# First feed-forward block: the last 14 of its 22 chunks as seven block products instead of eight

## The chip, the cores and the metric

The kernel runs on one core of a Trainium2 chip. The metric is the device time of one execution, in microseconds; of several executions the median counts. A profile of one execution was taken by the hardware profiler.

## The reference

One step of a decoder layer: two half-weight SwiGLU blocks ("first FFN" and "second FFN") around a mixer, for 512 prompt tokens and 8 sampled ones, 520 in all.

```
def half_ffn(x, g, w_gate, w_up, w_down):
    h = rmsnorm(x, g)
    return x + 0.5 * ((jax.nn.silu(h @ w_gate) * (h @ w_up)) @ w_down)
...
xp = half_ffn(xp, norm_ffn1[l], ffn1_w_gate[l], ffn1_w_up[l], ffn1_w_down[l])
...
mp, rc, rs, rw, rv = mixer_prompt(rmsnorm(xp, norm_mix[l]), *mw)
...
xp = half_ffn(xp, norm_ffn2[l], ffn2_w_gate[l], ffn2_w_up[l], ffn2_w_down[l])
```

The model width is 1024 (8 blocks of 128), the hidden width of an FFN 2816 (22 chunks of 128). The mixer begins with one projection of the normed x by `w_mix_in`. One more output, `win_kv_sample`, is the 8 window buffers of 512 rows moved up by one row: 4 MB that are copied from DRAM to DRAM.

## The kernel before

All values are float32, and a product is made of three matmuls: each operand is split into a high part (rounded to the type that TensorE multiplies) and a low remainder, and hi by hi, hi by lo and lo by hi are added in PSUM. The token axis of 520 is always two halves of 260, since a PSUM bank takes no more.

**Classic units.** A unit is 128 columns of a weight against all eight blocks of x: 8 x 3 x 2 = 48 matmuls of 128x128 by 128x260. A load of SyncE (SP) brings two units' weights, 1 MB, into one of two tiles `raw`. ScalarE (ACT) writes the high part into one of four slots of `whi` (`hi`, L904), GpSimd (POOL) the low part into `wlo` (`lo`, L744), TensorE (PE) runs the unit (L2134) into one of four accumulators, VectorE (DVE) empties it. Two chunks are four units: gate, gate, up, up. DVE scales them by the norm's reciprocal root (L1404), ACT applies silu, DVE multiplies (L1408), ACT and DVE split the result into `hh` and `hl` (L1008, L1411). PE waits in a unit for its `lo` and for the accumulator of four units ago; `hi(u + 4)` waits until PE has finished unit u.

**First FFN before.** 12 chunks in classic units (24), 8 down units of 12 chunks each, then 10 chunks (20 units) and 8 down units of 10. A down unit adds its result, halved, to x (`xT`, L1418) and, in the second set, DVE prepares the mixer's norm from the new x block (`prep`: L1341, L1345, L1352) and ACT its high part (L927). The loop is `ffn` on each engine.

**Second FFN before.** It uses seven block products instead of eight: two chunks are the 2 x 2 x 2 block problem (gate and up) x (two halves of the model width) x (two token halves). With four sums of weight quarters (S1 to S4) and three sums of token blocks, seven products named g1, S2, g2, S3, S1, u2, S4 of 24 matmuls each (L2481) replace 8 x 24. The 22 chunks run in phases of 8, 8 and 6; a phase is its groups of seven products and then four pairs of down units (L2504). Weights come through a ring of six slots in the `raw` tiles, 512 KB a load; ACT splits high (L1211), DVE low (L1836). POOL builds the sums in DRAM by its own DMAs, 512 KB each: per slice of two chunks four copies and four accumulating ones. They are issued from `sums_step` (copies L802, accumulates L808), one and a half steps per classic unit from the first FFN to the mixer's input units. A round of eight steps begins with a wait for all copies and accumulates so far. PE makes the token sums' first use wait at the ScalarE step L1263, where the second FFN begins.

**SP's order.** SP issues loads in program order: constants (with `cs`, the rotation table), the first FFN's loads, then the DRAM-to-DRAM copy of the window rows (L601), a 16 KB copy (L602), and the loads of `w_mix_in` (first two as two halves each, L616, the others L618).

## Time and profile before

| | |
|---|---|
| median of 3 runs | 1370.82 us (1370.68 to 1373.19) |
| the profiled execution | 1373.05 us |
| its span, first to last instruction | 1371.2 us |
| PE busy | 1336.0 us, 97% of the span, 11340 matmuls |
| DVE, ACT, POOL busy | 725.3, 568.7, 457.7 us (53, 41, 33%) |
| DMA packets | 215.45 MB, 157 GB/s over the span |

The first FFN runs from about 163 to 541 us of the span, the mixer to about 1000, the second FFN from there to 1357. Busy shares are means over stages with different limits; what a stage waits for is read from that stage.

### The profile page before, as it was taken

The numbers are of one execution on the slowest core, as the hardware profiler recorded it, in microseconds if no ns is written. First come the engines' busy times: TensorE is split into PE (matmuls) and PEld (weight loads), VectorE is DVE, ScalarE is ACT, GpSimd is POOL, SyncE is SP. The second block draws the span as 40 slices with busy tenths as digits, with TensorE's granted clock in tenths as the row PEclk, the third lists the DMA queues.
The fourth block names the chain that finished last, engine by engine and source line by source line (L and its number), as shares of the span: only waits on it lengthen the run. The fifth ranks groups of instructions, "written<-read, shape, count | busy, mean of one in ns | idle before, by whom it ended". The sixth has DMA issues, their size and how long they took to land.

```text
span 1371.2 us, 26793 instructions
## 1 busy us (share of the span) xinstructions
PE 1336.0 (97%) x11340; PEld 1280.0 (93%) x11340; DVE 725.3 (53%) x1121; ACT 568.7 (41%) x891; POOL 457.7 (33%) x305
## 2 busy tenths in 40 slices
PE   5999999999999999999999999999999999999998
PEld 5999899999999999999865569999999999999997
DVE  4777333340023266746667752222797746764763
ACT  5767622231122321222467754333555413442444
POOL 4430365575466544653035435444300000000000
PEclk9999999999999999999999999999999999999999
DMA  8631177897788754984444343323445534652521
GB/s 298 226 123 62 55 234 210 228 254 166 168 227 224 191 200 153 216 186 117 140 156 176 133 139 93 93 92 108 154 124 167 172 119 130 198 159 88 177 70 63
DMA packets 164183, 215.45 MB, mean 157 GB/s; under 512 B 7206, under 2 KB 153354, under 8 KB 161860
## 3 DMA queue, kind: packets, MB, share of 16 engines
q1 hardware_dynamic: 131852, 134.48, 31.3%
q0 software_dynamic: 32016, 79.70, 21.9%
q8 instruction: 62, 1.02, 0.3%
q14 instruction: 21, 0.17, 0.0%
q10 hardware_dynamic: 232, 0.09, 0.0%
HBM read 210.49 MB, written 54.09 MB: 193 GB/s over the span
## 4 chain that ended last, share of the span: by engine, by line
PE 90%; DVE 3%; ACT 3%; DMA 1%; POOL 1%; issue 1%; SPq 0%; ACTq 0%; DVEq 0%
PE bank L2134 50%; PE bank L2481 15%; PE bank L2504 9%; PE bank L2071 6%; PE bank L1996 4%; DMA w<-w_cmpv 1%; PE bank L2260 1%; POOL sm L848 1%; PE bank L2287 1%; ACT sm L1092 1%; PE bank L2333 1%; ACT XT1h L947 0%; PE bank L2318 0%; ACT XT0h L947 0%; DVE kt L1642 0%
## 5 line engine op out<-in xcount | busy, mean ns | idle before, releaser
L744 POOL TENSOR_TENSOR wlo<-raw,whi 128x1024 fp32r<-128x1024 f32 (+3 forms) x121 | 295.2, 2441 | 346.7 <-ACT whi L904 342.1
L904 ACT ACTIVATE whi<-raw 128x1024 fp32r<-128x1024 f32 (+3 forms) x122 | 127.3, 1046 | 409.9 <-PE bank L2134 403.8
L2134 PE MATMUL bank<-xh,whi 128*128 128x260 f32 x1312 | 265.7, 284 | 0.4 <-DVE vcS L1321 0.4
L2134 PE MATMUL bank<-xh,wlo 128*128 128x260 f32 x1312 | 264.8, 284 | 0.0
L2134 PE MATMUL bank<-xl,whi 128*128 128x260 f32 x1312 | 264.4, 283 | 0.0
L2134 PEld LDWEIGHTS bank<-xh,whi 128*128 128x128 f32 x1312 | 203.1, 189 | 1.1 <-DVE vcS L1321 0.5
L2134 PEld LDWEIGHTS bank<-xh,wlo 128*128 128x128 f32 x1312 | 202.7, 189 | 0.0
L2134 PEld LDWEIGHTS bank<-xl,whi 128*128 128x128 f32 x1312 | 202.2, 189 | 0.0
L1211 ACT ACTIVATE whi<-raw 128x1024 fp32r<-128x1024 f32 (+1 forms) x101 | 101.3, 1033 | 75.9 <-PE bank L2504 56.9
L1836 DVE TENSOR_TENSOR wlo<-raw,whi 128x1024 fp32r<-128x1024 f32 (+1 forms) x101 | 120.1, 1198 | 22.3 <-ACT whi L1211 22.3
L1404 DVE TENSOR_TENSOR tmp<-bank,rr 128x520 f32<-128x520 f32 x44 | 30.8, 700 | 148.5 <-PE bank L2134 148.4
L2481 PE MATMUL bank<-th,whi 128*128 128x260 f32 x264 | 74.6, 282 | 0.0
L2481 PE MATMUL bank<-tl,whi 128*128 128x260 f32 x264 | 74.4, 282 | 0.0
L2481 PE MATMUL bank<-th,wlo 128*128 128x260 f32 x264 | 74.4, 282 | 0.0
L2504 PE MATMUL bank<-h2h,whi 128*128 128x260 f32 x352 | 71.0, 283 | 0.0
L2134 PE MATMUL bank<-hl,whi 128*128 128x260 f32 x352 | 70.9, 283 | 0.0
L2504 PE MATMUL bank<-h2h,wlo 128*128 128x260 f32 x352 | 70.9, 283 | 0.0
L2134 PE MATMUL bank<-hh,wlo 128*128 128x260 f32 x352 | 70.8, 282 | 0.0
L2504 PE MATMUL bank<-h2l,whi 128*128 128x260 f32 x352 | 70.8, 282 | 0.0
L2134 PE MATMUL bank<-hh,whi 128*128 128x260 f32 x352 | 70.7, 282 | 0.0
L1314 DVE TENSOR_TENSOR XT0l<-bank,XT0h 64x512 fp32r<-64x512 f32 x64 | 44.1, 689 | 26.2 <-ACT XT0h L947 25.4
L848 POOL TENSOR_SCALAR sm<-sm,fct 128x512 f32<-128x512 f32 (+3 forms) x32 | 38.7, 1219 | 48.7 <-DVE fct L1677 48.4
(424 smaller groups left out, 3081.9 us busy)
## 6 DMA issues: line engine op xcount, KB each, us to landing
raw<-weight_sum SPq DMA_DIRECT2D x44, 512.0 KB, 3.9
raw<-w_mix_in SPq DMA_DIRECT2D x17, 1024.0 KB, 5.4
weight_sum<-ffn_w_up POOLq DMA_DIRECT2D x33, 512.0 KB, 8.0
weight_sum<-ffn_w_gate POOLq DMA_DIRECT2D x33, 512.0 KB, 5.2
raw<-ffn_w_gate SPq DMA_DIRECT2D x11, 1024.0 KB, 6.5
raw<-ffn_w_up SPq DMA_DIRECT2D x11, 1024.0 KB, 7.5
weight_sum<-weight_sum POOLq DMA_DIRECT2D x22, 512.0 KB, 7.8
raw<-ffn_w_gate SPq DMA_DIRECT2D x22, 512.0 KB, 4.1
```

The lines of the kernel that those rows point to most:

```text
L744: pool.tensor_tensor(tile(wlo, w, k, u), raw_tile(u), tile(whi, w, k, u).bitcast(F32), ALU.subtract)\
L848: pool.tensor_scalar(v, v, fct[:, 0, i:i + 1], None, ALU.mult).then_inc(big_p, 1)
L904: act.activation(dst, src, ACT.Copy).then_inc(hi_done, 1)
L1211: act.activation(split6(whi, n, k), raw6(n, k).rearrange("p k (e n) -> p e k n", e=2), ACT.Copy).then_inc(hi6_done, 1)
L1314: ins = tt(dst, src, hi_.bitcast(F32), ALU.subtract)
L1404: tt(two(dst[:, :]), acc(g), two(rr[:, :]), ALU.mult).then_inc(acc_free, 1)
L1836: tt(split6(wlo, n, k), raw6(n, k).rearrange("p k (e n) -> p e k n", e=2), split6(whi, n, k).bitcast(F32), ALU.subtract)\
L1996: return pe.transpose(dst, src, ident[0:n, 0:n])
L2071: ins = pe.matmul(hid, w[:, kk, j, :], x[kk][b % 2][:, s, r:r + NCMP, :].rearrange("p c g -> p (c g)"), start=(s + r + n == 0), stop=(s == ...
L2134: ins = pe.matmul(acc(g)[:, h, :], w[:, u % WS, c, :], x[:, h * HT:(h + 1) * HT], start=(c == 0 and n == 0), stop=(c == k - 1 and n == 2))
L2481: ins = pe.matmul(bank[:, k0 + e, 0:HT], weight6(w, n, e, k), x[:, k, :], start=(open_ and k == 0 and m == 0), stop=(k == 3 and m == 2), s ...
L2504: ins = pe.matmul(bank[:, k0 + 2 * e + h, 0:HT], weight6(w, n, e, k), x[:, c, h * HT:(h + 1) * HT], start=(c == 0 and m == 0), stop=(q == ...
```

## The change

The first FFN becomes 8 chunks in classic units (16), 8 down units of those 8 chunks, and then 14 chunks in seven products, in phases of 8 and 6 chunks, with the second FFN's code made general in a stage number `st` (0: first FFN, 1: second).

What moves with it:

- **Token sums.** Stage 0 needs sums of token blocks too. DVE makes them (`token_sums(0)`, `token_sums(1)`) from x after the last classic up unit and ahead of emptying the classic down units; ACT rounds them (`turned_sums`).
- **Weight sums.** A second set, for the first FFN (7 slices, 28 copies and 28 accumulates): 16 steps in the opening, behind four blocks of compressed rows, then two per classic unit. The second FFN's sums are issued in the down phases of stage 0 (two per down load), in the mixer's input units (one each) and later mixer units (two each).
- **SP.** `cs` and, behind it, the copy of the window rows and the mixer's first loads come after the ring of stage 0, whose slots lie in the same `raw` tiles; SP first waits for the ring's last low split (`lo6_wait`).
- **Down units of stage 0.** The result is scaled by -0.5 over the norm's root into `gd` and added to x in a second DVE operation; in the last phase `prep` for the mixer's norm follows each.
- Tiles: `s1`, `s2`, `s3` are reused in place of `nu`, and `gs` is 520 wide; `down_ev` counts once per down unit.

The core of the diff:

```diff
+PHASES = ((8, 6), (8, 8, 6))
+ST_FIRST = (F1_FIRST, 0)
...
@@ SP
             for t, n in ((cmask, "c_cmask"), (tri, "c_tri"), (valid, "c_valid"), (mcs, "c_mcs"), (e16, "c_e16"),
-                         (e8, "c_e8"), (cs, "c_cs")):
+                         (e8, "c_e8")):
...
-            ffn_loads(L_F1, kview(a["ffn1_w_gate"][0]), kview(a["ffn1_w_up"][0]), a["ffn1_w_down"][0])
+            first_loads(kview(gate_[0]), kview(up_[0]), down_[0])
...
+            stage_loads(0)
+            lo6_wait(sp, 0, N1 - 1)
+            sp.wait_ge(h_ready, H0[1])
+            sp.dma_start(cs[:], a["c_cs"]).then_inc(const_loaded, 16)
             sp.dma_start(a["win_kv_sample"][0, :, 0:SEQ - 1], a["state_win_kv"][0, :, 1:SEQ]).then_inc(win_s, 16)
...
@@ POOL
+            for k in range(12, 16):
+                pool.wait_ge(hid_done, k)
+                sums_steps(0, 4)
+            for u in range(U_F1, U_M1):
                 lo(u)
-                for _ in range(0 if U_M1 - 9 <= u < U_M1 else 2 if u % 2 else 1):
-                    sums_step(step)
-                    step += 1
+                sums_steps(0, 2)
+            for ph in range(len(PHASES[0])):
+                for dp in range(DC // 2):
+                    for q in range(2):
+                        lo6_wait(pool, 0, down_at(0, ph, dp, q))
+                        if ph == 0 or dp < 2:
+                            sums_steps(1, 2)
+            for u in range(U_M1, U_M3 - 1):
+                lo(u)
+                sums_steps(1, 1)
...
@@ ACT
+            first_part()
+            for d in range(DC):
+                if d < 4:
+                    hi(U_M1 - 4 + d)
+                if d == 1:
+                    turned_sums(0)
+                if d == 2:
+                    turned_sums(1)
+                if d in (1, 2):
+                    hi6(0, d - 1)
+                if d >= 5:
+                    act.wait_ge(acc_free, group(U_M1 - DC + d) + 1)
+                    hi6(0, d - 3)
...
@@ DVE
+            def token_sums(k):
+                for c in range(4):
+                    t = tmp[7][:, 0:HT]
+                    ms.wait()
+                    if k == 0:
+                        ms.did(ts(t, xT[:, c, high], gain(c), None, ALU.mult))
+                        ms.wait()
+                        ms.did(stt(u1f[:, c, :], xT[:, c, low], gain(c), t, ALU.mult, ALU.subtract))
+                        ms.wait()
+                        ins = stt(u2f[:, c, :], xT[:, c + 4, high], gain(c + 4), u1f[:, c, :], ALU.mult, ALU.add)
...
+            first_part()
+            token_sums(0)
+            token_sums(1)
+            ms.did(ts(nrr[:, :], rr[:, :], -0.5, None, ALU.mult))
+            for d in range(DC):
+                g = group(U_M1 - DC + d)
+                dve.wait_ge(grp_done, g + 1)
+                stt(two(xT[:, d, :]), acc(g), 0.5, two(xT[:, d, :]), ALU.mult, ALU.add).then_inc(acc_free, 1)
+                if d in (2, 3, 5, 6):
+                    lo6(0, d - (2 if d < 4 else 3))
+            for ph in range(2):
+                for gr in range(groups(0, ph)):
+                    seven(0, ph, gr)
+                down_part(0, ph, prep if ph == 1 else None)
...
@@ PE
-            ffn(U_F1, 0, 0, last_compressed)
+            first_part(last_compressed)
+            pe.wait_ge(x2_done, 6)
+            for ph in range(2):
+                for gr in range(groups(0, ph)):
+                    for name in products(0, ph, gr):
+                        product(0, ph, gr, name)
+                for dp in range(DC // 2):
+                    down_pair(0, ph, dp)
```

How instructions move, at the places where the stages meet (rows in program order; in brackets the counters an instruction waits for).

DVE at the end of a classic part, before: the last up unit, then at once the first down unit's residual (`xT<-bank,xT`).

```order
L1408 TENSOR_TENSOR tmp_61<-tmp_58,tmp_59 128x520
L1411 ISA
L1411 TENSOR_TENSOR hl<-tmp_61,hh 128x520
L1399 REGISTER_ALU
L1399 COMPARE_AND_BRANCH
L1418 SCALAR_TENSOR_TENSOR xT<-bank,xT 128x520
L1341 TENSOR_TENSOR tmp_64<-xT 128x520
L1352 SCALAR_TENSOR_TENSOR xl<-xT,gn_73,xh 128x520
```

The same place now: the end of `token_sums(1)` (tiles `u4f`, `xlf`), its two splits and the scaled root `nrr`, and only then the residuals.

```order
L1504 TENSOR_SCALAR tmp_64<-xT,gn_73 128x260 [waits m_step]
L1505 SCALAR_TENSOR_TENSOR u4f<-xT,gn_73,u2h 128x260
L1507 SCALAR_TENSOR_TENSOR xlf<-xT,gn_73,tmp_64 128x260 [waits m_step]
L1508 TENSOR_TENSOR u4f<-u4f,u2l 128x260
L1519 TENSOR_TENSOR xl<-xlf,xh 128x4x260 [waits ffn_x_done]
L1520 TENSOR_TENSOR u4l<-u4f,u4h 128x1040
L1631 TENSOR_SCALAR nrr<-rr 128x520
L1635 SCALAR_TENSOR_TENSOR xT<-bank,xT 128x520 [waits grp_done] x3
L1526 TENSOR_TENSOR wlo<-raw_53,whi 128x2x512 [waits ring_hi]
L1635 SCALAR_TENSOR_TENSOR xT<-bank,xT 128x520 [waits grp_done]
```

ACT over the same down units now; `whi<-raw 128x1024` are the classic splits, `128x2x512` the ring's.

```order
L955 ACTIVATE whi<-raw_53 128x1024 [waits grp_done,raw0_loaded]
L955 ACTIVATE whi<-raw_53 128x1024 [waits grp_done]
L1104 ACTIVATE u1h<-u1f 128x1040 [waits ffn_x_done]
L1106 ACTIVATE u2h<-u2f 128x1040
L1062 ACTIVATE whi<-raw_53 128x2x512 [waits ring0_loaded]
L955 ACTIVATE whi<-raw_54 128x1024 [waits grp_done,raw1_loaded]
L1104 ACTIVATE xh<-xlf 128x4x260 [waits ffn_x_done]
L1106 ACTIVATE u4h<-u4f 128x1040
L1062 ACTIVATE whi<-raw_54 128x2x512 [waits ring1_loaded]
L955 ACTIVATE whi<-raw_54 128x1024 [waits grp_done]
L1062 ACTIVATE whi<-raw_53 128x1024 [waits grp_done,ring2_loaded,acc_free]
```

Twenty-eight DVE operations of the token sums with their four splits now stand between the last up unit and the first residual, and on ACT the four copies of the token sums stand between the splits of the classic down units.

SP where the first FFN's loads end, before and now (`128x8x128` are halves of the mixer's first loads).

```order
L590 DMA raw_54<-ffn_w_down 128x10x256 [waits lo_done]
L601 DMA win_kv_sample<-state_win_kv 8x8x16352
L602 DMA conv_sample<-state_conv 8x512
L616 DMA raw_53<-w_mix_in 128x8x128 [waits lo_done]
L616 DMA raw_54<-w_mix_in 128x8x128 [waits lo_done]
```

```order
L630 DMA raw_54<-ffn_w_down 128x2x256 [waits ring_lo]
L655 DMA cs<-c_cs 128x1040 [waits h_ready,ring_lo]
L657 DMA win_kv_sample<-state_win_kv 8x8x16352
L658 DMA conv_sample<-state_conv 8x512
L672 DMA raw_53<-w_mix_in 128x8x128 [waits lo_done]
L672 DMA raw_54<-w_mix_in 128x8x128 [waits lo_done]
```

The window copy stood behind the last classic loads, two loads ahead of the mixer's weights; now it stands behind the wait for the ring's last low split (`ring_lo`), with `cs` in front of it.

POOL at the end of the classic part now; `wlo<-raw` are the low splits, the others weight sums.

```order
L776 TENSOR_TENSOR wlo<-raw_53,whi 128x1024 [waits hi_done]
L802 DMA weight_sum_4<-ffn_w_gate 512x256
L807 DMA weight_sum_4<-weight_sum_2 512x256 [waits weight_sums_added,weight_sums_copied]
L776 TENSOR_TENSOR wlo<-raw_53,whi 128x1024 [waits hi_done]
L807 DMA weight_sum_2<-weight_sum_1 512x256
L807 DMA weight_sum_1<-ffn_w_up 512x256
L776 TENSOR_TENSOR wlo<-raw_54,whi 128x1024 [waits hi_done]
L807 DMA weight_sum_3<-ffn_w_up 512x256
L807 DMA weight_sum_4<-weight_sum_2 512x256 [waits weight_sums_added,weight_sums_copied]
L776 TENSOR_TENSOR wlo<-raw_54,whi 128x1024 [waits hi_done]
L807 DMA weight_sum_2<-weight_sum_1 512x256
L807 DMA weight_sum_4<-weight_sum_2 512x256 [waits weight_sums_added,weight_sums_copied]
L776 TENSOR_TENSOR wlo<-raw_53,whi 128x1024 [waits hi_done] x2
```

Three of the accumulates wait for all earlier sums there, the last two within two units, and the splits behind them wait with them.

## Rows read from the trace of the kernel before

**Rows 1.** Head of the page: busy us (share of span) xinstructions, and the chain's shares.

```profile
PE 1336.0 (97%) x11340; PEld 1280.0 (93%) x11340; DVE 725.3 (53%) x1121; ACT 568.7 (41%) x891; POOL 457.7 (33%) x305
...
PE 90%; DVE 3%; ACT 3%; DMA 1%; POOL 1%; issue 1%; SPq 0%; ACTq 0%; DVEq 0%
```

**Rows 2.** Waits of PE, whole execution: for whom, us in total, times, longest.

```profile
PE bank L2481 <- ACT s L1263: 3.0, 1, 3.0
```

**Rows 3.** Stretches of the first FFN: from:to length, busy per engine (count), clock, DMA, GB/s.

```profile
165.00:277.00 112.00, 112.00 (x935) 112.00 (x934) 35.05 (x39) 32.14 (x39) 70.26 (x48) 1.00 0.82 226
277.00:300.00 23.00, 23.00 (x194) 23.00 (x192) 9.71 (x9) 7.80 (x9) 18.06 (x11) 1.00 1.07 270
```

**Rows 4.** L744 from 400, L1951 from 1140: min/median/max ns, first and last start.

```profile
L744 POOL TENSOR_TENSOR wlo<-raw,whi x11: 2397/2399/2654, 398.1 to 455.7; 128x1024 fp32r<-128x1024 f32 x11
...
L1951 DVE TENSOR_TENSOR nu<-s,bank x4: 695/696/697, 1150.2 to 1210.5; 128x520 f32<-128x520 f32 x4
```

**Rows 5.** Stretches of the second FFN, columns as in rows 3.

```profile
1110.00:1170.00 60.00, 60.00 (x503) 60.00 (x502) 35.99 (x42) 20.26 (x23) 0.00 (x0) 1.00 0.43 126
```

**Rows 6.** Page, costliest groups: line engine op, shapes xcount | busy, mean ns | idle before.

```profile
L904 ACT ACTIVATE whi<-raw 128x1024 fp32r<-128x1024 f32 (+3 forms) x122 | 127.3, 1046 | 409.9 <-PE bank L2134 403.8
...
L1836 DVE TENSOR_TENSOR wlo<-raw,whi 128x1024 fp32r<-128x1024 f32 (+1 forms) x101 | 120.1, 1198 | 22.3 <-ACT whi L1211 22.3
```

**Rows 7.** Groups by shape, DVE, whole execution; columns as in rows 6.

```profile
L1862 DVE TENSOR_TENSOR b1l<-b1f,b1h 128x260 fp32r<-128x260 f32 x4 | 1.7, 429 | 2.2 <-ACT t1h L1232 2.2
```

**Rows 8.** Groups by shape, DVE, 500 to 545 (last down units of the first FFN).

```profile
L1345 DVE TENSOR_TENSOR tmp<-tmp,tmp 128x520 f32<-128x520 f32 x7 | 19.1, 2722 | 0.2
L1418 DVE SCALAR_TENSOR_TENSOR xT<-bank,xT 128x520 f32<-128x520 f32 x6 | 4.2, 700 | 11.8 <-PE bank L2134 11.8
```

**Rows 9.** Groups by shape, POOL, 343 to 456.

```profile
L744 POOL TENSOR_TENSOR wlo<-raw,whi 128x1024 fp32r<-128x1024 f32 x19 | 47.8, 2516 | 42.3 <-ACT whi L904 42.3
L808 POOL DMA_DIRECT2D weight_sum<-ffn_w_up x7 | 8.3, 1296 | 0.0
L802 POOL DMA_DIRECT2D weight_sum<-ffn_w_gate x9 | 5.7, 634 | 0.0
```

**Rows 10.** Page, DMA issues: out<-in engine op xcount, KB each, median us to landing.

```profile
weight_sum<-weight_sum POOLq DMA_DIRECT2D x22, 512.0 KB, 7.8
```

**Rows 11.** SP's issues L601 and L616, columns as in rows 4; landing.

```profile
L601 SPq DMA_DIRECT2D win_kv_sample<-state_win_kv x1: 855/855/855, 488.2 to 488.2; - x1
...
L616 SPq DMA_DIRECT2D raw<-w_mix_in x4: 368/482/7817, 502.2 to 517.0; - x4
...
DMA to landing us min/median/max: 3.8/8.6/14.2
```

**Rows 12.** DMA views, 492 to 513 (40 slices) and 496 to 500.

```profile
GB/s 376 1132 128 4 4 0 997 0 0 0 623 374 0 0 0 748 249 0 0 374 498 132 4 12 881 424 156 43 0 872 125 0 0 623 249 125 5 3 129 321
DMA packets 1380, 5.04 MB, mean 240 GB/s; under 512 B 38, under 2 KB 1307, under 8 KB 1314
...
DMA packets 8, 0.52 MB, mean 131 GB/s; under 512 B 0, under 2 KB 0, under 8 KB 0
```

**Rows 13.** Second FFN's last down phase, 1322 to 1358: L1836 on DVE, L2504's last matmul form.

```profile
L1836 DVE TENSOR_TENSOR wlo<-raw,whi x4: 682/954/1225, 1327.2 to 1336.3; 128x1024 fp32r<-128x1024 f32 x2, 128x512 fp32r<-128x512 f32 x2
...
L2504 PE MATMUL bank<-h2h,wlo x96: 278/282/291, 1323.0 to 1357.0; 128*128 128x260 f32 x96
```

**Rows 14.** Stretch behind the wait of rows 2, columns as in rows 3.

```profile
1034.00:1038.00 4.00, 4.00 (x23) 4.00 (x23) 3.65 (x5) 1.97 (x3) 0.00 (x0) 0.57 0.64 174
```

**Rows 15.** A stretch of the opening, columns as in rows 3.

```profile
120.00:140.00 20.00, 19.24 (x166) 18.72 (x164) 14.91 (x24) 14.42 (x24) 0.00 (x0) 1.00 0.00 1
```

**Rows 16.** Waits of POOL, 165 to 545, columns as in rows 2.

```profile
POOL wlo L744 <- ACT whi L904: 139.6, 55, 5.2
POOL weight_sum L808 <- DMA weight_sum<-ffn_w_gate: 13.7, 5, 4.7
```

**Rows 17.** Page, DMA queue of SP: packets, MB, share of 16 engines' span.

```profile
q1 hardware_dynamic: 131852, 134.48, 31.3%
```

More of the change, by code:

```diff
@@ L167, in ring_k, with groups, special, products @@
-def ring_k(n):
-    for ph in range(3):
-        r = n - f2_base(ph) - 7 * F2_GROUPS[ph]
+ST_G0 = (group(U_M1 - 1) + 1, U_F2 + OFF_M)
+ST_FIRST = (F1_FIRST, 0)
+H0 = (F1_FIRST, DFC)
+S0 = (0, 7)
+SLICES = tuple((DFC - c) // 2 for c in ST_FIRST)
+LAST_CLASSIC = (U_M1 - 4, U_F2 - 4)
+def groups(st, ph):
+    return PHASES[st][ph] // 2
+def special(st, ph, gr):
+    return (st, ph, gr) == (1, 0, 0)
+def products(st, ph, gr):
+    return FIRST_PRODUCTS if special(st, ph, gr) else PRODUCTS
+def load_at(st, ph, gr, name):
+    return st_base(st, ph) + 7 * gr + products(st, ph, gr).index(name)
@@ new lines, in down_at, with group_at, emptied_at, down_emptied @@
+def down_at(st, ph, dp, q):
+    return st_base(st, ph) + 7 * groups(st, ph) + 2 * dp + q
+ST_LOADS = (st_base(0, len(PHASES[0])), st_base(1, len(PHASES[1])))
+def group_at(st, ph, gr):
+    return sum(k // 2 for k in PHASES[st][:ph]) + gr
+def emptied_at(st, ph, gr, name):
+    order = FIRST_EMPTIED if special(st, ph, gr) else EMPTIED
+    return ST_G0[st] + st_base(st, ph) + 7 * gr + order.index(name) + 1
+def down_emptied(st, ph, d):
+    return ST_G0[st] + st_base(st, ph) + 7 * groups(st, ph) + d + 1
@@ L1983, in _ @@
+                down_part(1, ph, last_sum if ph == 2 else None)
             last_sum(DC - 1)
@@ L2511, in _ @@
             for ph in range(3):
-                for gr in range(F2_GROUPS[ph]):
-                    for name in products(ph, gr):
-                        product(ph, gr, name)
+                for gr in range(groups(1, ph)):
+                    for name in products(1, ph, gr):
+                        product(1, ph, gr, name)
                         if name == "S1" and (ph, gr) == (0, 0):
```

803 lines of the change are left out of this document (410 added, 393 removed).

## Prediction

> **What bounds the kernel now.** I read the page first: TensorE is busy 97% of the span and carries 90% of the chain that ended last [rows 1]. Then its waits: the list for the whole execution holds only short ones outside the opening, and the longest of those, 3.0 us, stands where the second FFN enters its seven products [rows 2]. In the first FFN it waits for nothing: 112.00 of 112.00 and 23.00 of 23.00 us busy [rows 3]. So less TensorE work there is less time, one for one, provided nothing new makes it wait. The change has to be weighed at its two seams (classic units into seven products, seven products into the mixer) and in the transfers.
>
> **Part 1, fewer matmuls.** A classic unit takes 5.76 us (eleven weight splits, 398.1 to 455.7), so two chunks, four units, take 23.0. In the second FFN a group of seven products takes 20.1 us (1150.2 to 1210.5 for three) [rows 4]. Seven groups are converted: 7 x 2.94 = **-20.6 us**. Down units keep their matmul count. Inside such groups and in the down units between them TensorE is busy 60.00 of 60.00 us [rows 5], with the same per-product work on VectorE and ScalarE, so I cost the steady stretches at nothing; their cover is that VectorE is busy 36 of 60 there.
>
> **Part 2, seam one.** Today VectorE empties each classic down unit as it ends. Now it first makes the token sums, since they read x before the residual is added: 12 small operations, two long, 16 small, two long, one more, and only then the first down unit's residual. There are four accumulators, so the fifth down unit waits for that one. Clock from the end of the last up unit: TensorE can go on until 4 x 5.76 = 23.0. On ScalarE the first turned sums stand behind a weight split that waits for the second down unit: 11.5 + 1.05 + two copies of 1.05 [rows 6] = 14.7. VectorE then needs two splits of 1.2 [rows 6] (17.1) and 16 operations of 0.43 [rows 7] (24.0), ScalarE two copies (26.1), VectorE two splits, one operation (0.43 again) and the residual of 0.70 [rows 8] (29.6). The least stall is 29.6 - 23.0 = 6.6 us. To that comes GpSimd: beside its weight splits, VectorE's operations with two SBUF inputs took 2.72 us where the one with a PSUM input took 0.70 [rows 8]. GpSimd's split takes 2.5 us [rows 9], and its last weight-sum steps wait twice for an accumulate, 7.8 us to landing [rows 10], which pushes three splits into about 20 to 29 on this clock, onto the 16 operations and what follows. None held gives 6.6, all three 14.1; I take two, **+11.5 us**.
>
> **Part 3, seam two.** The 4 MB copy of the window rows and the first loads of the mixer weights now wait until the ring's last split, because the ring lives in the same raw tiles. Today the copy is issued at 488.2 and the first mixer load at 502.2 [rows 11], far ahead of the first FFN's end at 541. The copy is slow by itself: in the rate by slices it shows as eight bursts, the first near 492.5, the last near 510 [rows 12], and a quiet 4 us holds eight packets with 0.52 MB [rows 12], so eight packets of 65 KB run side by side and eight such waves take some 20 us, to 512.5. The first mixer load, two transfers queued behind it on SP 0.4 us apart, was complete when the later one landed, 14.2 us after its issue [rows 11]: at 516.8, 4.3 after the copy. The quickest of the next load's took 3.8 [rows 11]. When does the copy start now? The second FFN's last phase has the same form: its last ring split starts at 1336.3, is done at 1337.0, and its last matmul starts at 1357.0 [rows 13], so 20 us ahead; the norm's work on two blocks now stands between, two operations more of 0.70, so 18.6. The constant load in front costs as much as a load of that size, about 4: the copy runs from 14.6 before TensorE's end to 5.4 after it, the first mixer load is complete at 9.7, and a split on ScalarE (1.05) and one on GpSimd (2.5) make 13.2. TensorE has nothing else to do: **+13 us**. Ends: 10.5 if the constants cost nothing, 15 if the last split comes 2 us later, and zero if the loads are not held (first rival).
>
> **The clock.** After the 3 us wait of today the granted clock was 0.57 over the next 4 us, 1.00 in the stretches of rows 3 and 5 [rows 14]: 0.43 x 4 = 1.7 us lost, most of that time at 1.2 GHz instead of 2.4. Two stalls: **+3.4 us**, 1.7 if one passes without it, 5 if a longer idle costs more.
>
> **Part 4, weight sums and transfers.** The first 16 steps of the new sums lie in the opening, where the DMA share is 0.00 and GpSimd idle [rows 15]: nothing. After that it is eight steps per four units instead of six. GpSimd per four units: four splits 10.1, four accumulates 5.2 and four copies 2.5 to issue [rows 9], and a wait of up to 4.7 for the last copy [rows 16]: 22.5 of 23.0, so it just keeps up. Transfers: the share was 0.82 in this part [rows 3]; two loads of 1 MB per four units at 3.2 us per MB (429 us for 134 MB [rows 17]) are 0.29 of it, so the sums are 0.53 and become 0.71: in all 1.00. In 277 to 300 the share was 1.07 and TensorE had no gap [rows 3]. I take nothing, with up to 8 us as the other end. The second FFN's sums move into the first FFN's down phases, the mixer's input units and its later units; GpSimd has no splits in the ring's time, and all are done before they are loaded. Nothing. GpSimd's and SP's other rows keep their order.
>
> **Sum.** -20.6 + 11.5 + 13.0 + 3.4 = **+7.3 us**. It is made against the profiled execution, 1373.05 us (span 1371.2), which is 2.2 above the median of 1370.82; so about **1378 us** as a median. With its own ends (6.6 to 14.1, 10.5 to 15, 1.7 to 5) this case runs from 1369 to 1384. About 0.2%, 2.7 us, is what a measurement of this kernel can tell from no change.
>
> **Rivals.** *The copy does not hold the mixer loads* (faster): their packets flow beside the copy's, and land some 13 us after issue at worst, ahead of need. For it: 1307 packets under 2 KB passed between the copy's waves [rows 12]. Against: the loads were complete only after the last wave [rows 11, 12]. Then seam two is free: -20.6 + 11.5 + 1.7 = -7.4, 1363.5 us. Between lies a shorter copy: at 3.2 us per MB, SP's mean [rows 17], its 4.19 MB would take 13.4 us instead of 20, and the sum would be +0.7, 1371.5, no change. By the Trainium skill (DMA: Bandwidth & Descriptors, Anatomy of one DMA) a transfer takes about 2 us plus its bytes at 436 GB/s, which for this copy is 11.6 us as an estimate, and the sum by it -1.1 us. The eight waves of rows 12 speak against it here, so I follow the rows.
>
> *VectorE slips through at seam one*: GpSimd's splits fall outside the sums, and both seams cost their least: -20.6 + 6.6 + 10.5 + 1.7 = -1.8, 1369, no change. For it: GpSimd's three late splits need only come 5 us later. It decides if all of them start behind the second turned sums.
>
> *The first part becomes transfer-bound* (slower still): with the share at 1.00 each round of sums runs over, GpSimd's wait grows, its splits come late, and the ring's first sum load waits for all sums. 2 us per round over four rounds is 8: 1386. Against it: GpSimd idled 139.6 us in front of its splits in the first FFN [rows 16]. By the Trainium skill (DMA: Bandwidth & Descriptors, Queues, rings and completion order) an engine takes turns between queues that have work, so that weight loads would keep at least half of it; the raw loads' landings seen here neither show nor deny it.
>
> **How the numbers follow.** Forecast 0.55; copy not holding 0.17; a shorter copy or VectorE slipping through 0.14; transfer-bound 0.10; 0.04 for a change that gains more, with both seams short. Forecast and transfer-bound lie above 1373.5: slower 0.65. No change 0.14 and a small part of the forecast's lower end: 0.15. Faster 0.20. The range of 1363 to 1388 takes in the first rival and the transfer-bound case.
>
> **What would show it.** Right: a TensorE wait of 6 to 14 us on the residual of the first down unit, four units after the last classic up unit; a second of 10 to 15 us at the first mixer unit, on GpSimd's split, behind a raw load that landed late; granted clock near half just behind each; groups of seven at 20.1 us in the first FFN; VectorE operations of 2.7 us inside the token sums. Wrong: no wait at the first mixer unit, the mixer load landing before the stage's end; or waits on weight splits within the classic units, or on the ring's loads.

## The result, and the profile after

The change makes the kernel slower: median 1449.53 us (1444.45 to 1455.57, 4 runs) beside 1370.95 us for the kernel before in the same comparison, a ratio of 1.057 with an interval of 1.053 to 1.062. The forecast was 1378 us (1363 to 1388): right in sign, wrong by 72 us. The profiled execution took 1455.57 us, its span is 1453.8, so 82.6 us more than the span of before, and the account below is made between these two spans.

The stages, read from TensorE's first and last matmul of each (us; the last column is the best variant found, told further down):

| stage | before | change | variant |
|---|---|---|---|
| classic units of the first FFN (24, now 16) | 139.6 | 103.2 | 93.6 |
| their 8 down units | 68.9 | 77.9 | 46.2 |
| before: 2nd classic part and its downs; now seven products and theirs | 172.9 | 222.0 | 222.0 |
| seam into the mixer | 0.1 | 13.8 | 0.1 |
| mixer, input units and attention | 273.4 | 275.3 | 273.5 |
| mixer, later units | 142.8 | 188.5 | 142.7 |

The first FFN went from 381.4 to 403.1 (+21.7), the seam costs 13.7, attention 1.9, the later mixer units **45.7**: 83.0, less 0.3 in the rest. More than half of the loss stands in a stage that the forecast left at nothing.

Head of the page of the changed kernel (columns as in [rows 1]), then the chain's shares:

```profile
PE 1342.2 (92%) x11172; PEld 1283.4 (88%) x11172; DVE 832.0 (57%) x1264; ACT 593.9 (41%) x931; POOL 398.9 (27%) x325
...
PE 68%; DMA 11%; POOL 10%; DVE 5%; ACT 3%; issue 3%; SPq 0%; ACTq 0%; DVEq 0%; POOLq 0%
```

TensorE has 168 matmuls fewer and is busy 6 us longer. Its share of the chain fell from 90% to 68%; DMA and GpSimd, 1% each before [rows 1], are 21%. Before, the longest wait behind the opening was 3.0 us [rows 2]; TensorE's waits over the whole execution now begin so:

```profile
PE bank L2260 <- POOL wlo L776: 50.6, 10, 13.5
PE bank L2260 <- DVE xT L1635: 15.8, 1, 15.8
PE bank L2260 <- DVE h2l L1486: 9.9, 2, 8.5
```

The second is seam one, forecast at 11.5; the first holds seam two (13.5), the waits of the later mixer units (31.4) and those of the classic units (5.7). Stretches of the changed kernel (columns as in [rows 3]):

```profile
165.00:255.00 90.00, 84.27 (x670) 83.51 (x669) 30.32 (x24) 19.00 (x25) 58.90 (x45) 0.96 1.00 239
255.00:300.00 45.00, 33.92 (x255) 33.20 (x254) 26.68 (x36) 12.00 (x14) 18.66 (x13) 0.85 0.91 211
300.00:360.00 60.00, 45.41 (x355) 45.44 (x356) 33.34 (x32) 14.95 (x16) 8.10 (x4) 0.86 0.49 139
360.00:420.00 60.00, 60.00 (x502) 60.00 (x501) 45.53 (x55) 28.87 (x37) 2.56 (x4) 1.00 0.61 185
895.00:1000.00 105.00, 75.71 (x541) 74.70 (x540) 21.94 (x25) 27.38 (x36) 52.04 (x45) 0.82 0.94 220
```

The groups of seven run as forecast, 60.00 of 60.00 (fourth row, as [rows 5]). In the classic part the DMA share is 1.00, as forecast, but TensorE no longer fills its time; in the later mixer units the share is 0.94. (The share adds up the time of all packets over 16 engines; it was read at 1.07 in [rows 3] and at 1.20 in 584 to 588 of the change, so 1.00 is no ceiling.) The kernel before, in its later mixer units:

```profile
820.00:940.00 120.00, 120.00 (x988) 119.80 (x987) 32.99 (x42) 44.26 (x57) 53.75 (x28) 0.99 0.31 95
```

What GpSimd does there now (its waits, 895 to 1010):

```profile
POOL weight_sum L807 <- DMA weight_sum<-ffn_w_gate: 44.3, 4, 11.5
POOL weight_sum L807 <- DMA weight_sum<-ffn_w_up: 11.9, 1, 11.9
POOL weight_sum L807 <- DMA weight_sum<-weight_sum: 5.4, 1, 5.4
```

These waits for earlier sums to land add up to 61.6 us in a stretch of 115, up to 11.9 us at a time where [rows 16] had 4.7. The split of the next unit is behind them in program order, and TensorE waits for the split: 31.4 of the 50.6 us above lie in this stretch, and the clock, 0.82 over it, takes most of what is left of the 45.7. Two starts of a round of eight steps, in GpSimd's timeline (start, duration, engine, instruction; in brackets the idle time before):

```profile
927.99 1.05 POOL L807 DMA_DIRECT2D weight_sum<-weight_sum  x1 [11.54 <-DMA weight_sum<-ffn_w_gate]
...
953.16 1.04 POOL L807 DMA_DIRECT2D weight_sum<-weight_sum  x1 [11.26 <-DMA weight_sum<-ffn_w_gate]
```

The round takes 25.2 us, 11.3 of them a wait for its last copy. Of the four units whose splits lie in it, two have weights of 128x512 and are half as long: the 32 units of this stage took 142.8 us before, 17.9 for four. So TensorE is done with a round's units well before GpSimd is done with the round.

In the classic part the same (waits of GpSimd, 165 to 345), and the DMA view of 200 to 260 (queue: packets, MB, share of 16 engines):

```profile
POOL weight_sum L807 <- DMA weight_sum<-ffn_w_gate: 24.8, 4, 8.7
POOL weight_sum L802 <- issue: 14.0, 2, 7.5
POOL weight_sum L807 <- DMA weight_sum<-weight_sum: 9.0, 1, 9.0
```

```profile
q0 software_dynamic: 6790, 10.32, 79.2%
q1 hardware_dynamic: 4436, 4.48, 22.1%
...
raw<-ffn_w_up SPq DMA_DIRECT2D x2, 1024.0 KB, 12.3
```

GpSimd's queue (q0) takes 79% of the 16 engines, SP's loads 22%, and the loads of `ffn_w_up`, 1 MB each, land after 12.3 us. (The 14.0 us under "issue" are two gaps in front of a copy for which the profile shows no cause.) The kernel before, in the same window, had 31.7% for SP's loads, which landed after 6.4 us, and for the sums:

```profile
q0 software_dynamic: 4723, 7.42, 55.9%
```

The late loads reach TensorE at the classic down units. Waits of ScalarE there (255 to 300):

```profile
ACT whi L955 <- DMA raw<-ffn_w_down: 8.8, 1, 8.8
```

ScalarE, in order, waits 8.8 us for a late down load, until 267.1, and behind it stands a copy of a hidden chunk (`h2h`). VectorE's split of that chunk, `h2l`, follows, and beside it run two splits of GpSimd:

```profile
268.83 6.42 DVE L1486 TENSOR_TENSOR h2l<-tmp,h2h 128x520 f32 x1 [10.12 <-ACT h2h L1051]
```

```profile
267.55 2.74 POOL L776 TENSOR_TENSOR wlo<-raw,whi 128x1024 fp32r<-128x1024 f32 x1
...
271.16 3.51 POOL L776 TENSOR_TENSOR wlo<-raw,whi 128x1024 fp32r<-128x1024 f32 x1
```

The next `h2l` takes 0.70 us; this one takes 6.42 and ends 0.6 us behind the second split. So of TensorE's 8.5 us on `h2l`, ahead of seam one, about 2.8 are the late load's and 5.7 a VectorE operation held by GpSimd; the forecast has no such wait. Then seam one itself. First VectorE, then GpSimd around 298 (start, duration, engine, instruction):

```profile
297.69 7.92 DVE L1504 TENSOR_SCALAR tmp<-xT,gn 128x260 f32<-128x260 f32 x1
```

```profile
297.48 1.01 POOL L807 DMA_DIRECT2D weight_sum<-weight_sum  x1 [8.99 <-DMA weight_sum<-weight_sum]
298.14 7.30 POOL L776 TENSOR_TENSOR wlo<-raw,whi 128x1024 fp32r<-128x1024 f32 x3
```

GpSimd came out of a wait of 8.99 us with three splits due, did them back to back, and one VectorE operation of the token sums, 0.36 us elsewhere, took 7.92. The scaled root (`nrr`) behind it took 2.57 beside one more split, and 0.42 in E1 below. The mechanism is the forecast's (splits that stand on VectorE's operations); the sums' wait made it three at once. By the Trainium skill (SBUF — State Buffer, Who interferes with whom) VectorE in some of its modes and GpSimd hold one pair of SBUF ports exclusively, for a whole instruction; the trace agrees that an operation is held rather than slowed, and shows besides that it stayed out for three in a row.

Seam two is as forecast. SP's issues of the first mixer loads (columns as in [rows 11]):

```profile
L672 SPq DMA_DIRECT2D raw<-w_mix_in x4: 446/2210/20085, 545.5 to 569.1; - x4
...
  ACT whi L955: 14.2, 1
...
DMA to landing us min/median/max: 6.5/15.7/26.4
```

The copy was issued at 543.8, the first load, issued at 546.0, is complete 26.4 us later, at 572.4: 10.1 us behind TensorE's end at 562.3, where the forecast had 9.7. The clock behind the three waits of this part (columns as in [rows 3]):

```profile
272.00:282.00 10.00, 5.32 (x23) 5.02 (x24) 8.68 (x12) 1.70 (x2) 3.64 (x3) 0.50 1.19 246
...
576.00:580.00 4.00, 3.93 (x18) 3.94 (x19) 3.93 (x4) 0.41 (x1) 2.98 (x3) 0.50 0.45 131
```

```profile
314.00:320.00 6.00, 5.41 (x25) 5.44 (x26) 4.54 (x6) 0.00 (x0) 0.00 (x0) 0.50 0.84 262
```

All of that time at 1.2 GHz: half of 5.3, of 6 (314.6 to 320.7) and of 4 us, so 2.7, 3.0 and 2.0 us lost.

### The profile page after: what moved, and what is told of

Its sections match the earlier page's. It is cut to its first block, busy times and chain, and to the rows that moved or that the text cites. A ratio compares the mean times of both kernels' runs of the same rounds, so it can differ in the third digit from the quotient of the medians.

```text
span 1453.8 us, 26586 instructions
## 1 busy us (share of the span) xinstructions
PE 1342.2 (92%) x11172; PEld 1283.4 (88%) x11172; DVE 832.0 (57%) x1264; ACT 593.9 (41%) x931; POOL 398.9 (27%) x325
## 4 chain that ended last, share of the span: by engine, by line
PE 68%; DMA 11%; POOL 10%; DVE 5%; ACT 3%; issue 3%; SPq 0%; ACTq 0%; DVEq 0%; POOLq 0%
PE bank L2311 24%; PE bank L2260 17%; PE bank L2334 12%; DMA weight_sum<-ffn_w_gate 6%; PE bank L2197 6%; POOL wlo L776 5%; PE bank L2122 4%; POOL weight_sum L807 3%; DMA raw<-w_mix_in 2%; PE bank L2447 1%; POOL weight_sum L802 1%; POOL sm L899 1%; PE bank L2474 1%; DMA raw<-ffn_w_down 1%; DMA weight_sum<-ffn_w_up 1%
## 5 line engine op out<-in xcount | busy, mean ns | idle before, releaser
L776 POOL TENSOR_TENSOR wlo<-raw,whi 128x1024 fp32r<-128x1024 f32 (+1 forms) x85 | 223.0, 2664 | 131.5 <-ACT whi L955 131.4
L1062 ACT ACTIVATE whi<-raw 128x1024 fp32r<-128x1024 f32 (+1 forms) x166 | 166.2, 1031 | 154.8 <-PE bank L2334 85.1
L2260 PE MATMUL bank<-xh,whi 128*128 128x260 f32 x864 | 182.3, 293 | 43.2 <-POOL wlo L776 42.8
L1526 DVE TENSOR_TENSOR wlo<-raw,whi 128x1024 fp32r<-128x1024 f32 (+1 forms) x166 | 196.7, 1194 | 37.5 <-ACT whi L1062 37.5
L955 ACT ACTIVATE whi<-raw 128x1024 fp32r<-128x1024 f32 (+1 forms) x86 | 83.0, 975 | 281.1 <-PE bank L2260 92.0
L2260 PE MATMUL bank<-xl,whi 128*128 128x260 f32 x864 | 179.5, 290 | 0.0
L2260 PE MATMUL bank<-xh,wlo 128*128 128x260 f32 x864 | 178.8, 289 | 0.0
L2260 PEld LDWEIGHTS bank<-xh,wlo 128*128 128x128 f32 x864 | 138.5, 196 | 0.0
L2334 PEld LDWEIGHTS bank<-h2l,whi 128*128 128x128 f32 x576 | 88.8, 188 | 0.0
L2334 PEld LDWEIGHTS bank<-h2h,wlo 128*128 128x128 f32 x576 | 88.8, 188 | 0.0
L2334 PEld LDWEIGHTS bank<-h2h,whi 128*128 128x128 f32 x576 | 88.6, 188 | 0.0
```

The source lines that it names most:

```text
L776: pool.tensor_tensor(tile(wlo, w, k, u), raw_tile(u), tile(whi, w, k, u).bitcast(F32), ALU.subtract)\
L955: act.activation(dst, src, ACT.Copy).then_inc(hi_done, 1)
L1062: act.activation(split6(st, whi, n, k), raw6(n, k).rearrange("p k (e n) -> p e k n", e=2), ACT.Copy).then_inc(hi6_done, 1)
L1526: tt(split6(st, wlo, n, k), raw6(n, k).rearrange("p k (e n) -> p e k n", e=2), split6(st, whi, n, k).bitcast(F32), ALU.subtract)\
L2260: ins = pe.matmul(acc(g)[:, h, :], w[:, u % WS, c, :], x[:, h * HT:(h + 1) * HT], start=(c == 0 and n == 0), stop=(c == k - 1 and n == 2))
L2334: ins = pe.matmul(bank[:, k0 + 2 * e + h, 0:HT], weight6(st, w, n, e, k), x[:, c, h * HT:(h + 1) * HT], start=(c == 0 and m == 0), stop=(q ...
```

## The experiments

The theory was that Part 4 of the prediction fell: two sum steps per unit ask more of the DMA engines than they have, loads and sums land late, and GpSimd's splits wait behind its sums. Rivals were that the two seams are most of the loss, that the sums' waits sit at a bad step of their round whatever the load is, and that GpSimd is short of time by itself. What each theory says of a run stands in the quoted text ahead of its result.

**E1: Sums out of the later mixer units.** They are issued one per two products in the first FFN and two per mixer input unit instead.

```diff
             for ph in range(len(PHASES[0])):
+                for k in range(7 * groups(0, ph)):
+                    if k % 2 == 0:
+                        lo6_wait(pool, 0, st_base(0, ph) + k)
+                        sums_steps(1, 1)
...
             for u in range(U_M1, U_M3 - 1):
                 lo(u)
-                sums_steps(1, 1)
+                sums_steps(1, 2)
...
                 lo(u)
-                if u >= U_M3 + 4:
-                    sums_steps(1, 2)
```

> The second FFN's 41 sum steps that lie in the mixer's later units go into the groups of seven products of the first FFN (one per two products, 24) and into the mixer's input units (two per unit instead of one); none is left in the later units. Theory A (sums beside classic units are what cost there): the later units take 143 us as before the change instead of 188.5, so the whole is 40 to 46 us shorter (about 1405), if the ring's groups stay at 20.1 us; if the input units, now at two per unit, lose time instead, by 5 to 10 us there. Theory B (the later units are slow for another reason, such as the order of loads on SP): no less than 180 us there and less than 10 us in all.

1417.24 us, 1.033 (1.029 to 1.037) of before. The later mixer units are back at 142.8, exactly as before the change. But the input units with the attention went from 275.3 to 289.9, more than the 5 to 10 us that the text allowed: the rate of two per unit had only been moved there. Its stretches (columns as in [rows 3]; 567 to 720 input units, 860 to 1000 later ones):

```profile
567.00:720.00 153.00, 141.34 (x1139) 138.39 (x1140) 117.99 (x139) 35.58 (x51) 84.48 (x62) 0.95 0.98 235
860.00:1000.00 140.00, 140.00 (x1159) 139.80 (x1159) 38.99 (x51) 49.74 (x63) 63.87 (x34) 0.99 0.30 92
```

In the change the input units, at one per unit, had a share of 0.78 and TensorE busy 142.46 of 144. So two steps per unit cost time in both places. By which way they do it in the input units was not followed: TensorE's longer waits there are 5.4 us on `scs` and 3.1 on `ui`, both VectorE's, and only 1.7 on splits.

**E2: Window copy behind the first two mixer loads.**

```diff
-            sp.dma_start(a["win_kv_sample"][0, :, 0:SEQ - 1], a["state_win_kv"][0, :, 1:SEQ]).then_inc(win_s, 16)
-            sp.dma_start(a["conv_sample"][0, :, 0, :], a["state_conv"][0, :, 1, :]).then_inc(out_s, 16)
...
                 n = L_M1 + k
+                if k == 2:
+                    sp.dma_start(a["win_kv_sample"][0, :, 0:SEQ - 1], a["state_win_kv"][0, :, 1:SEQ]).then_inc(win_s, 16)
+                    sp.dma_start(a["conv_sample"][0, :, 0, :], a["state_conv"][0, :, 1, :]).then_inc(out_s, 16)
```

> Only the place of the 4 MB window copy changes: SP issues the first two mixer loads ahead of it. Theory A (those loads are held behind the copy): the wait at the first mixer unit, 13.8 us with some 2 us at half clock behind it, is gone, 13 to 16 us less (about 1435). Theory B (the load is late because SP may issue it only after the ring's last split, copy or not): at most 4 us less.

1440.97 us, 1.050 (1.046 to 1.054): 8.6 us less than the change. The wait at the seam is gone (0.1 instead of 13.8), so the copy holds the loads; but the loads after the second now stand behind it, and the mixer's input and attention took 280.8 instead of 275.3. The other stages moved little (classic down units 75.4, later units 184.0).

**E3: First half of the token sums ahead of the classic units**, and the second half's rounding ahead of the weight split of the second down unit.

```diff
@@ DVE
-            first_part()
             token_sums(0)
+            first_part()
             token_sums(1)
...
@@ ACT
+            turned_sums(0)
             first_part()
             for d in range(DC):
+                if d == 1:
+                    turned_sums(1)
                 if d < 4:
                     hi(U_M1 - 4 + d)
-                if d == 1:
-                    turned_sums(0)
-                if d == 2:
-                    turned_sums(1)
```

> The first half of the token sums is made ahead of the classic part, the rounding of the second half stands ahead of the split of the second down unit. Theory A (the chain of VectorE and ScalarE operations in front of the first residual makes the wait of 16 us at the fifth down unit): that wait falls below 5 us, 12 to 18 us less with its clock (about 1433). Theory B (GpSimd's held splits and late loads set that time, whatever the chain's length): the wait stays above 10 us and less than 6 us are gained.

1433.53 us, 1.045 (1.040 to 1.050). The classic down units took 63.0 instead of 77.9. TensorE's waits in 160 to 345:

```profile
PE bank L2259 <- DVE h2l L1485: 8.5, 2, 7.1
```

The 15.8 us on the residual are gone, the wait on `h2l` is still there, with an operation of 5.99 us in it. That one is not seam one's.

**E4: Rounds shifted by one step**, so that their waits fall on other units at the same rate.

```diff
-                sums_steps(0, 4)
+                sums_steps(0, 4 if k < 15 else 5)
...
-                            sums_steps(1, 2)
+                            sums_steps(1, 3 if ph == dp == q == 0 else 2)
```

> One step more in the opening and one more at the first down load shift all later steps by one, so that a round's last copy is issued with its neighbour ahead of a split, and the wait for the round comes behind that split. Transfers are the same. Theory A (the DMA engines are full in the classic part and in the mixer's later units, so that the wait only moves): less than 12 us gained, later units above 175 us. Theory B (the wait in front of the split is what costs, the engines have room): classic part 99 to 93 us, later units 188 to below 160, 30 us or more in all (about 1415).

1446.67 us, 1.054 (1.051 to 1.057), 2.9 us less than the change, within the spread of the change's own runs (1444.45 to 1455.57); classic units 107.8 (worse), later mixer units 179.7 (better). Moving the wait by one step does not help; other places in the round were not tried.

**E5: Accumulates as plain copies**: the additions are left out; number, order, waits and bytes to write stay.

```diff
-                pool.dma_start(sums[st][k][:, columns(st, t)], src, accum_op=ALU.add).then_inc(sums_added, 16)
+                pool.dma_start(sums[st][k][:, columns(st, t)], src).then_inc(sums_added, 16)
```

> The accumulating transfers become plain copies: the additions are left out, so the weight sums are not the sums, while the number of transfers, their bytes to write, their issues and all waits stay. Theory A (the time the accumulating transfers take on the DMA engines is what fills them): the mixer's later units fall from 188.5 to 150 us or less, classic part and its down units from 181 to 165 or less, the whole by 45 us or more (about 1400); seam two keeps its 13.8 us. Theory B (the number of GpSimd's issues and waits is what costs): less than 15 us gained.

1399.24 us, 1.020 (1.017 to 1.023): 50 us of the loss gone without a step moved. Classic units 93.5, later mixer units 155.7. Its DMA view of 200 to 260:

```profile
q0 software_dynamic: 3015, 10.99, 49.0%
```

About the same megabytes of sums (10.99 beside 10.32) took 49.0% of 60 us of the 16 engines instead of 79.2%: 2.7 us per MB instead of 4.6. TensorE is busy 90.00 of 90.00 in 165 to 255, at a share of 0.80. GpSimd issues as many transfers in both. The packets differ, 3015 beside 6790, so what of the gain is the addition and what the smaller packets is not shown.

GpSimd's own work got shorter too: over the whole execution its splits fell from 223.0 to 188.2 us, and the issues of its sums, which overlap the splits in part, from 185 to 90. So the rival that GpSimd is short of time is not excluded by the total. A round of the later units parts the two (the round begins at 893.23; this is the start of the next):

```profile
912.57 0.63 POOL L807 DMA_DIRECT2D weight_sum<-weight_sum  x1 [6.68 <-DMA weight_sum<-ffn_w_gate]
```

It takes 19.3 us instead of 25.2. Of the 5.8 us saved 4.6 are the wait for landings (6.7 instead of 11.3) and 1.2 GpSimd's own work. Seam one stayed at 15.4 and seam two at 11.9: they are separate losses. The later units still lose 13 us, since a round of 19.3 is still longer than TensorE's 17.9 for its four units.

**E6: Window copy on 16 engines**, same place, cut into 16 rows of pieces instead of 8.

```diff
+            def sixteen(t):
+                return t.rearrange("b s c h d -> b (s c h d)").rearrange("b (p e) -> p b e", p=16)
+
-            sp.dma_start(a["win_kv_sample"][0, :, 0:SEQ - 1], a["state_win_kv"][0, :, 1:SEQ]).then_inc(win_s, 16)
+            sp.dma_start(sixteen(a["win_kv_sample"][0, :, 0:SEQ - 1]), sixteen(a["state_win_kv"][0, :, 1:SEQ])).then_inc(win_s, 16)
```

> Only the shape of the 4 MB window copy changes, 16 pieces per sample row block side by side instead of 8, in the same place on SP. Theory A (the copy's eight waves on half of the engines hold the mixer loads): the copy is through in about 10 us instead of 20, the wait at the first mixer unit falls from 13.8 to 3 to 6 us, 8 to 11 us less in all (about 1440). Theory B (what holds the loads is their place behind the ring's last split, not the copy's length): the wait stays above 11 us.

1441.76 us, 1.051 (1.048 to 1.054). The seam went from 13.8 to 5.7, of which TensorE waits (540 to 600):

```profile
PE bank L2263 <- POOL wlo L779: 5.4, 1, 5.4
```

The copy went out as 128 packets of 32,704 bytes from 545.0 to 557.7, instead of 64 of 65,408 from 546.1 to 568.6, and the last of the first loads landed after 18.4 us instead of 26.4. By the Trainium skill (DMA: Bandwidth & Descriptors, Why a DMA increments its semaphore by 16 and not by 1) a transfer is spread over as many engines as the largest number up to 16 that divides its slowest dimension on both sides, which is eight for the copy as it was; the eight packets side by side [rows 12] and this run agree.

**E7: The kernel before, with two sum steps per unit** instead of one and a half.

```diff
-                for _ in range(0 if U_M1 - 9 <= u < U_M1 else 2 if u % 2 else 1):
+                for _ in range(0 if U_M1 - 9 <= u < U_M1 else 2):
```

> The kernel before, with two weight-sum steps per unit instead of one and a half, nothing else. Theory A (eight steps per four classic units are more than the DMA engines carry beside the loads): TensorE waits for low splits in the first FFN, 5 to 20 us in all (1376 to 1391). Theory B (two per unit can be carried, the changed kernel's loss has another source): within 2 us of before.

1385.22 us, 1.009 (1.006 to 1.012), with the matmuls, token sums and copy of the kernel before. Nearly all of the loss stands in its first down units, 82.4 instead of 68.9. Its stretches (columns as in [rows 3]), then TensorE's longest wait:

```profile
165.00:255.00 90.00, 90.00 (x752) 90.00 (x751) 34.45 (x29) 25.55 (x31) 59.52 (x45) 1.00 0.93 246
255.00:300.00 45.00, 44.13 (x367) 43.95 (x367) 30.96 (x16) 11.02 (x13) 27.18 (x21) 1.00 1.05 277
300.00:320.00 20.00, 9.44 (x68) 8.93 (x67) 14.12 (x4) 4.03 (x4) 16.83 (x11) 0.73 1.12 251
```

```profile
PE bank L2134 <- DVE hl L1411: 10.6, 2, 9.3
```

Over 135 us at shares of 0.93 and 1.05 TensorE stays nearly full; the 24 classic units took 140.6 us instead of 139.6. Then the wait on the split of a hidden chunk appears as in the change, and not the one on low splits that theory A named (0.9 us in all). It is a held operation again:

```profile
304.12 12.11 DVE L1411 TENSOR_TENSOR hl<-tmp,hh 128x520 f32 x1 [4.23 <-ACT hh L1008]
```

Behind late down loads (ScalarE waits 5.0 and 3.8 us for two of them) GpSimd ran splits from 301.2, 306.0 and 310.7 with issues of sums between them, and VectorE's operation, 0.70 us elsewhere, ended 0.6 us behind the last. Unheld it would have ended at 304.8, before TensorE began to wait at 307.0.

**V2: A version with the sums spread.** Sums are built phase by phase, and SP waits for those of its phase alone; one step per classic up unit, none in the classic down units, one per two products, two per down load of the first phase (five loads) and one of the second (four), one per mixer input unit, one per two later units, the last in the second FFN. To that, the early token sums and the copy on 16 engines from above, the copy issued ahead of the ring's first load of S4.

```diff
             for u in range(U_F1, U_M1):
                 lo(u)
-                sums_steps(0, 2)
+                if u < 2 * F1_FIRST:
+                    sums_steps(1)
+            ring_sums(0, 0, 1, 2, 5)
+            ring_sums(0, 1, 1, 1, 4)
...
-                            if name[0] == "S" and first_chunk + gr == 0:
-                                sp.wait_ge(sums_added, 16 * 4 * (SLICES[0] + SLICES[1] * st))
+                            if name[0] == "S" and gr == 0:
+                                sp.wait_ge(sums_added, 16 * 4 * (SLICES[0] * st + sum(PHASES[st][:ph + 1]) // 2))
```

> A version that uses what was found: sums made phase by phase, each phase's just before its use (one step per classic unit, one per two products, one per mixer input unit, one per two later units, the last two phases' inside the second FFN), SP waiting for its phase's sums alone; token sums as in the run that made them early; the window copy on 16 pieces, in the ring's first group. Theory A (transfers are the bound wherever sums run at two per unit, and the two seams): all three losses go, and the saving of some 18 us is left: 1351 to 1358. Theory B (seven products in the first FFN cost time by themselves, or sums at one per unit still do): above 1365.

1355.45 us, 0.988 (0.985 to 0.991). Timed again:

> The version with the sums spread, once more and in five rounds: 1354 to 1357 us, a ratio of 0.986 to 0.990 to the kernel before.

1354.60 us (1354.12 to 1357.13, 4 runs) beside 1371.24: 0.988 (0.986 to 0.990), faster than the kernel before by 16.6 us and than the change by 95. Its stretches (columns as in [rows 3]; 820 to 940 lies in the later mixer units):

```profile
165.00:255.00 90.00, 90.00 (x751) 89.95 (x750) 49.63 (x45) 27.49 (x34) 54.46 (x32) 1.00 0.82 192
...
820.00:940.00 120.00, 120.00 (x1002) 120.00 (x1001) 38.18 (x43) 42.70 (x53) 65.63 (x44) 1.00 0.61 157
```

The 144 sums of the change are all there; none of TensorE's waits from the first FFN to the later mixer units is over 1.9 us. Three things are changed at once here; V3 takes one of them back.

**V3: That version with the token sums where the change has them**, which measures seam one alone.

```diff
@@ DVE
-            token_sums(0)
             first_part()
+            token_sums(0)
             token_sums(1)
```

> The version with the sums spread, but with the token sums where the change has them, between the last up unit and the first residual; GpSimd has no sums to wait for there, so its splits come on time. Theory A (of the 16 us at the fifth down unit the chain alone makes 6.6, the least stall of the prediction, and splits that come late and hold VectorE the rest): a wait of 6 to 9 us there, 7 to 11 us in all with its clock (1363 to 1366). Theory B (the chain alone makes most of the 16 us): a wait above 12 us, 1369 or more.

1368.20 us, 0.997 (0.996 to 0.999): 13.6 us more than the version before it. TensorE waits 10.8 us for the residual, between what the two theories gave. Two VectorE operations of the chain were held, the last one of the token sums and the scaled root (columns as in [rows 4]):

```profile
L1659 DVE TENSOR_SCALAR nrr<-rr x1: 2569/2569/2569, 283.1 to 283.1; 128x520 f32<-128x520 f32 x1
```

```profile
L1536 DVE TENSOR_TENSOR u4f<-u4f,u2l x4: 422/425/2620, 271.2 to 278.3; 128x260 f32<-128x260 f32 x4
```

Each lost about 2.2 us to one GpSimd split, so 10.8 less 4.4 leaves 6.4: the forecast's least of 6.6.

## Why the prediction was wrong

**Part 1 (fewer matmuls) was right.** Forecast -20.6 us; seven groups at 20.2 us, no gap in them, and with nothing else in the way the first FFN takes 361.8 instead of 381.4, -19.6.

**Part 2 (seam one) was right in mechanism, short in size.** Forecast 11.5, measured 15.8. The chain's least of 6.6 and the price of a held operation hold (10.8 with two held, where the forecast had 11.5 for two). In the change four splits fell on it, three on one operation (7.6 us) and one on the scaled root (2.1); with 6.6 that makes 16.3 beside the 15.8. What the term lacked is that the splits come back to back where GpSimd has just left a wait of 9 us; and E3 shows that the term can be had back. The same mechanism also acts ahead of the seam, on `h2l`, where the forecast priced nothing.

**Part 3 (seam two) was right.** 13.8 against 13, the first load complete 10.1 us after TensorE's end against 9.7. That it came so close is in part luck: the copy's packets began 16.2 us ahead of TensorE's end, not 14.6, and ran for 22.5 us, not 20, two misses that nearly cancel. The estimate of 11.6 us for the copy, which the prediction set aside for the rows, is half of that. The rivals that the copy does not hold the loads, that it is shorter, and that VectorE slips through at seam one fall.

**The clock** was forecast at 3.4 for two waits; the two cost 5.0, and the third wait 2.7.

**Part 4 (weight sums and transfers) is the step that failed**, in three sentences of it:

- "I take nothing, with up to 8 us as the other end". The share of 1.00 that it worked out is what came, but the cost was not nothing: the classic units took 9.6 us more than in the spread version (5.7 of it waits on splits), and the wait on `h2l`, a late load with a held operation behind it, 8.5 and its clock 2.7. The row that was to show the harmlessness, 1.07 over 23 us, could not show that: the share itself does no harm in E7 either, and the loss comes where TensorE needs VectorE's split at once while GpSimd catches up. Why two steps per unit cost 9.6 us in the change's classic units and 1.0 in E7's is not shown. The base of the scaling was wrong too: only 27 transfers of sums were issued in 165 to 277 of the kernel before, over 19.4 units, so 1.4 per unit rather than 1.5, and by its own DMA view they took 48.3% rather than the 0.53 left over from a mean load price. The two slips nearly cancel.
- "and a wait of up to 4.7 for the last copy [rows 16]: 22.5 of 23.0, so it just keeps up". The wait was taken from a share of 0.82. In the classic part sums now land after 8.5 to 11.9 us (medians of the three kinds) instead of 5.1 to 7.6, GpSimd's longest wait is 9.0 there and 11.9 in the later mixer units, and 0.5 us of slack cannot hold that. A landing time was carried to a load at which it does not hold. GpSimd's own items grew as well: in 165 to 262 a split took 3.24 us on average instead of 2.5, and the issue of a copy 1.27 to 2.21 instead of 0.6.
- "all are done before they are loaded. Nothing." The sums are done in time. But the later mixer units have classic splits on GpSimd, as the classic part does, and since half of the units are half as long, two steps per unit are more there: eight steps beside 17.9 us of TensorE's work, where the classic part has 23.0. The round took 25.2, and the stage 45.7 us more. This place was costed by its deadline alone, never by its share. It is the largest single term of the result.

That the accumulates, as they go out here, and not the number of steps make the sums land late is shown by E5 (50 us back; four fifths of what a round gains is its wait). That the rate costs in the mixer wherever it stands is shown by E1, and that it costs the kernel before too, in its down units, by E7; that a shift of the wait by one step does not help, by E4. The rival "transfer-bound" named the right mechanism at 0.10 and priced it at 8 us, for the first part alone; the argument against it, GpSimd's 139.6 us idle in front of splits, was read at the lighter load. The half of the engines that it left to the weight loads did not keep them on time: up and down loads landed after 10.9 to 12.3 us instead of 6.4.

The account of the 82.6 us, against the spread version's stages: classic units 9.6, down units 31.7 (9.9 for two waits on `h2l`, of them 5.7 a held operation; 15.8 for seam one; 5.7 of the clock behind both; 0.3 not assigned), seam two 13.7, attention 1.8, later mixer units 45.8: 102.6, less the 19.6 gained, is 83.0.

Left open: of the 1.9 us in the attention part no wait was singled out; the 14.0 us that GpSimd stood in front of copies in the classic part have no cause in the profile; and the price of an addition was not parted from that of its smaller packets.

## What to carry to other kernels

Work that is moved "where an engine is idle" is to be costed at its new place by that place's DMA share and by the in-order queue it is put into, and not only by whether it is done in time; the rate is to be taken per microsecond of the bounding engine's work there, not per unit. A landing time read at a share of 0.8 is no bound at 1.0. An engine that catches up runs its instructions back to back, and an operation of another engine that stands on it then waits for all of them; look for the places where the bounding engine needs that operation at once. Here the same sums spread thinner (one step per classic unit, one per two later mixer units), with both seams mended, turned 1.057 into 0.988.

## What had not been expected of the hardware

- An accumulating DRAM-to-DRAM transfer is dear. In 200 to 260 the sums (copies and accumulates mixed, 6790 packets) took 4.6 us of the 16 engines per MB, as copies (3015 packets) 2.7, SP's loads 3.0 (22.1% of 60 us for 4.48 MB).
- Landing times do not rise in step with the share: loads of 1 MB took a median of 6.4 us at a share of 0.82; at 1.00 the gate loads took 6.7, the up and down loads 11.4 and 10.9.
- A VectorE operation of 0.36 us was held for 7.92 us, through three GpSimd splits in a row, and not only for the first of them; one of 0.70 us was held for 12.11 in E7, through three splits with issues of sums between them.
